# Second layer's heads: the output projection and the products with values issued ahead of the scores

**Trace summary.** The page is one execution under the profiler, slowest core; times in us unless marked ns, Lnnn a source line. Parts: engine busy times, 40 slices in busy tenths (PEclk is TensorE's granted clock), DMA queues, the critical chain, the costliest instruction groups (busy, mean ns, idle before and its releaser), DMA issues.

```text
span 739.8 us, 9045 instructions
## 1 busy us (share of the span) xinstructions
PE 712.0 (96%) x3418; PEld 368.7 (50%) x3418; DVE 218.4 (30%) x765; ACT 143.7 (19%) x387; POOL 20.4 (3%) x38
## 2 busy tenths in 40 slices
PE   9999999999999998999999999999999999998995
PEld 8875546433333332335888866646433333332331
DVE  0256546312101210205001388536312101210205
ACT  0106602211101110100101278602211101110100
POOL 1210000000000000001100000000000000000000
PEclk9999999999999999999999999999999999999998
DMA  8993147999999999998985330147999999999992
GB/s 328 411 423 139 36 192 274 351 431 425 430 426 427 429 429 427 425 379 314 384 315 201 114 115 2 23 205 287 351 431 427 428 429 425 427 430 429 426 375 77
DMA packets 33003, 240.38 MB, mean 325 GB/s; under 512 B 2640, under 2 KB 4992, under 8 KB 21056
## 3 DMA queue, kind: packets, MB, share of 16 engines
q1 hardware_dynamic: 31296, 232.86, 77.3%
q0 software_dynamic: 1376, 4.84, 1.7%
q10 hardware_dynamic: 288, 2.10, 0.7%
HBM read 236.64 MB, written 3.15 MB: 324 GB/s over the span
## 4 chain that ended last, share of the span: by engine, by line
PE 82%; DMA 10%; DVE 6%; issue 1%; ACT 0%; SPq 0%; DVEq 0%
PE bank L938 38%; DMA tokens<-in_moe_w 9%; PE bank L1221 7%; PE bank L838 7%; PE bank L957 6%; PE bank L1071 3%; PE bank L1051 2%; PE bank L891 2%; PE bank L1360 1%; PE bank L1239 1%; PE bank L1297 1%; PE bank L986 1%; PE bank L1124 1%; PE bank L1305 1%; DVE work L2012 1%; PE bank L1173 1%
## 5 line engine op out<-in xcount | busy, mean ns | idle before, releaser
L938 PE MATMUL bank<-weight_slots,work 128*64 128x512 f32 x960 | 210.4, 594 | 1.9 <-DVE work L1832 1.1
L938 PEld LDWEIGHTS bank<-weight_slots,work 128*64 128x64 f32 x960 | 68.5, 137 | 138.8 <-issue 137.2
L938 PE MATMUL bank<-work 128*64 128x512 f32 x448 | 130.1, 601 | 6.5 <-DMA tokens<-in_moe_w 5.4
L1386 ACT ACTIVATE work<-bank 128x256 f32<-128x256 f32 (+5 forms) x104 | 48.7, 494 | 248.6 <-PE bank L991 152.5
L938 PEld LDWEIGHTS bank<-work 128*64 128x64 f32 x448 | 40.4, 139 | 91.3 <-issue 89.7
L1825 DVE TENSOR_TENSOR work<-work,bank 128x512 f32<-128x512 f32 x16 | 11.0, 688 | 217.5 <-PE bank L938 217.5
L938 PE MATMUL bank<-tokens,work 128*64 128x512 f32 x128 | 59.5, 620 | 0.0
L838 PE MATMUL bank<-weight_slots,work 128*128 128x512 f32 x128 | 59.4, 603 | 0.0
L1221 PE MATMUL bank<-tokens,weight_slots 128*128 128x256 f32 x256 | 55.7, 379 | 0.0
L957 PE MATMUL bank<-work 128*128 128x512 f32 x112 | 53.8, 606 | 0.0
L1221 PEld LDWEIGHTS bank<-tokens,weight_slots 128*128 128x128 f32 x256 | 48.6, 190 | 6.8 <-issue 0.2
(11 more groups left out here) (205 smaller groups left out, 630.4 us busy)
## 6 DMA issues: line engine op xcount, KB each, us to landing
weight_slots<-in_moe_w SPq DMA_DIRECT2D x52, 2048.0 KB, 21.8
work<-in_moe_w SPq DMA_DIRECT2D x28, 2048.0 KB, 23.8
tokens<-in_moe_w SPq DMA_DIRECT2D x6, 2048.0 KB, 29.0
weight_slots<-in_moe_w SPq DMA_DIRECT2D x16, 512.0 KB, 11.1
weight_slots<-in_moe_w SPq DMA_DIRECT2D x8, 1024.0 KB, 33.0
weight_slots<-in_nsa_w_in SPq DMA_DIRECT2D x4, 2048.0 KB, 18.8
weight_slots<-in_mla_w_o SPq DMA_DIRECT2D x2, 2048.0 KB, 32.8
weight_slots<-in_nsa_w_o SPq DMA_DIRECT2D x2, 2048.0 KB, 15.2
```

The source lines that it names most:

```text
L938: ins = pe.matmul(out[CAP * x:CAP * (x + 1), :], src(x, k), ws[x][:, k, cols], start=(k == 0), stop=(k == chunks - 1))
L1386: return act.activation(out, in_, ACT.Copy)
```

**Timings so far.**

- time, median of 3: 740.41 us (740.0 to 743.3)
- the profiled execution's own time: 741.65 us
- its span: 739.8 us
- PE busy: 712.0 us (96%)
- DVE busy: 218.4 us (30%)
- ACT busy: 143.7 us (19%)
- stretch 449.44 to 455.33 us (one turn of the loop): PE / DVE / ACT busy: 5.89 / 5.12 / 5.18 of 5.89 us
- stretch 455.33 to 461.22 us (the next turn): PE / DVE / ACT busy: 5.89 / 4.92 / 5.17 of 5.89 us
- granted TensorE clock in both stretches: 1.00

**Computes.**

```python
def nsa_mixer(x, w_in, w_phi_k, w_phi_v, cmp_pos, w_o):
    ...
    def attend(args):
        ...
        sc = where(vis_c, q·k_cmp * scale - slopes * dist_c, NEG_INF)   # compressed keys
        p_c = softmax(sc) * any(vis_c);  o_c = p_c @ v_cmp
        ...
        sc = where(dist_s >= 0, q·k_sel * scale - slopes * dist_s, NEG_INF)
        p_s = softmax(sc);  o_s = p_s @ v_sel                          # selected blocks
        ...
        sc = where(vis_w, q·k_w * scale - slopes * dist_w, NEG_INF)
        p_w = softmax(sc);  o_w = p_w @ v_w                            # window
        return g[0] * o_c + g[1] * o_s + g[2] * o_w
    ...
    return o.reshape(b, s, h * d) @ w_o
```

**Patch.** In the loop over pairs, the turns for pairs 0 and 1 stay as they are. From the third turn on, TensorE gets the projection of pair `i - 2` first, then the products with values of pair `i - 1`, then the scores of pair `i + 2`, then the transposes of pair `i`. Before, the scores of pair `i + 2` came first. No instruction is added or removed, and the order on the other engines is the same.

```diff
             for i in range(HEAD_PAIRS):
-                if i + 2 < HEAD_PAIRS:
+                if i < 2:
                     nsa_scores(i + 2)
                 if i == 0:
                     fill(selected_values(1, (6, 7)), "vs")
-                if i >= 2:
-                    project("nsa", 0, 0, (i - 2,))
                 if i == 1:
                     for src in ("pcT", "vrep", "vs", "vwg0", "vwg1"):
                         drained(pe, src)
+                if i >= 2:
+                    project("nsa", 0, 0, (i - 2,))
                 if i:
                     values_of(i - 1)
+                if 2 <= i < HEAD_PAIRS - 2:
+                    nsa_scores(i + 2)
                 probs_T(i)
             values_of(HEAD_PAIRS - 1)
             rest_of_projection("nsa", 1, "x3T")
```

**Effect.** Change in run time: +0.56%.

| | before | with the change |
|---|---|---|
| median of 9 executions each, side by side | 743.30 us (739.78 to 745.0) | 746.54 us (744.95 to 748.44) |
| ratio, 95% interval | | 1.0056 (1.0034 to 1.0078) |
| the profiled execution's own time / span | 741.65 / 739.8 us | 747.38 / 745.5 us |
| granted TensorE clock, whole span | 0.990 | 0.992 |

The kernel became slower by 0.56%, which on the base of 743.3 us is 4.2 us (2.5 to 5.8). This ratio is that of the means, 746.65 and 742.49 us; the medians in the table lie 3.24 us apart. The median of 740.41 us from which the prediction started came from three executions of the same program; six more moved it to 743.3 us. One of twelve executions of the first kernel under "Experiments" was in a slower state, 1233.31 us at a granted clock of 0.557, and is left out of that kernel's ratio.

A forecast was written before the change was run, and what follows sets the result against it. The prediction took TensorE to set the pace in the second layer's heads. It added 0.34 us for the third turn and 3.7 us of later waits, 4.0 us in all, to 740.41 us: 744.4 us, range 742.4 to 746.2.

The forecast's parts named there:

- the base: Whole kernel before the change: a median of 740.41 us, from which the prediction started.
- The sum of 4.0 us: Second layer's heads: 0.34 us lost in the third turn plus 3.7 us of later waits.
- The first turn: Third turn of the heads' loop: projection starts near 443.89 us where scores started at 443.55, 0.34 us lost.
- Four waits of 0.92 us, 3.7 us in all: Turns for pairs 3 to 6: TensorE waits before each projection, a loop of 6.81 us against its 5.89.
- Everything after the heads moves along: Last transposes, rest of the projection and expert weights: they hang on the heads' end and move with it.
- ScalarE had slack: Heads' loop: ScalarE's exponentials of a pair end before VectorE wants them; no size given.

The follow-up runs named there:

- the first kernel under "Experiments": The changed kernel with VectorE's copy of nsa_o moved ahead of its reads of the scores; median 741.28 us, ratio 0.9979 to the kernel before.

**Why the prediction was right about the mechanism and wrong about the time.**

**The main cause.** From the third turn on TensorE first issues the projection of pair i - 2, which needs VectorE's copy of that pair's output. In VectorE's order this copy stands behind its reads of the scores of pair i + 1, which TensorE now writes late in the turn, behind projection and values. So scores, reads, copy, projection, values and the next scores form a loop of 6.92 us, against turns of 5.89 us that TensorE did without a wait before. TensorE waits 0.96 us ahead of four projections and 1.05 us ahead of the first. With nothing but that copy moved ahead of the reads, these waits vanish and the kernel takes 741.28 us, ratio 0.9979 (0.9964 to 0.9994) to the kernel before, against 1.0056 (1.0034 to 1.0078) with the change. With the copy moved the other way, 2.34 us later, the waits grow from 0.96 to 3.30 us.

**The step that failed: the base.** The prediction added 4.0 us for the heads to 740.41 us and gave 744.4 us, with a range of 742.4 to 746.2; measured were 746.54 us. The 740.41 was the median of three executions. Over nine, side by side with the changed kernel, the kernel before had a median of 743.3 us, with single times from 739.78 to 745.0, and in a later session 742.31 us. The sum of 4.0 us did not cause the miss: with the 4.58 us that the heads really grew by, the old base gives 745.0 us, still inside the range and 1.5 us under the measured time. The range had room for an error of the sum, not for the base's own scatter, of which the three times given (740.0 to 743.3) already showed 3 us. As a ratio the forecast was 744.4 / 740.41 = 1.0054, and 1.0056 was measured. That closeness is in part luck, since the sum was 0.6 us short of what the trace shows and the interval of the measured ratio is 3.3 us wide.

Part of the base's scatter is visible in the two traces: the changed kernel began the scores of pair 1 at 431.13 us and the kernel before at 429.69, 1.44 us apart in code that is the same. In the first 50 us of the changed kernel's run the granted clock was 0.97 and not 1.00, and the weight products of line 1071, at 25 to 55 us, took 25.1 us and not 23.4. The kernel before had a dip of its own, 0.97 between 250 and 300 us, where the changed kernel had 1.00.

**The first turn: right.** Foreseen were 0.34 us lost there, because the copy ends later than the last read that the scores had waited for. The trace has the projection at 445.38 us. Shifted by the 1.44 us, the scores of before would stand at 443.55 + 1.44 = 444.99: 0.39 us lost.

**Four waits of 0.92 us, 3.7 us in all: right in kind, short in size.** The prediction put the loop at 6.81 us and took off 5.89 us for a turn. The turns are 6.89, 6.91, 6.92 and 6.92 us long. The stretch from scores to projection was put at 3.87 us and is 3.98: the first read starts 1.28 us after the scores (456.48 - 455.20), where 1.17 had been taken from an earlier pair, whose scores do not follow the products with values. And the last of the four turns took only 5.79 us before (467.01 - 461.22), as the turn behind it begins without scores. So the four turns grew by 27.64 - 23.46 = 4.18 us (from 445.38 to 473.02 now, from 443.55 to 467.01 before). The idle time of 0.96 us that the rows show is less than what a turn grew by, because TensorE's own work now fills 5.93 to 5.96 us of it. With the 0.39 us of the first turn this makes 4.57 of the 4.58 us by which the heads grew, where the sum said 4.0.

**Everything after the heads moves along: right.** From the rest of the projection to the end, 262.1 us before and 261.8 us after. The experts' stage did not take up the delay. ScalarE had slack, as foreseen: no product with values waits for it in the changed kernel's turns.

**Where the wait went.** The change did remove its target, the 0.66 us that TensorE waited ahead of the scores of pair 4 for VectorE to empty the score banks. The Trainium skill, "Perfetto Trace Analysis", section "Optimization Strategy", advises to find which semaphore a gap waits on and to make that dependency start sooner. Here the trace agrees: the order that issues other work into the gap costs 4.58 us of heads, and the order that also lets the copy start sooner gains 1.51 us.

**What to carry to other kernels.**

Before moving work ahead on one engine, follow what that work waits for on the other engine, with everything that stands before it in that engine's order, and sum the whole loop back to the moved instruction: slack on the other engine turns into a wait per turn once the loop exceeds the turn. If it does, move the producer on the other engine too, here one copy ahead of eight reads. Give a forecast as a difference or ratio, and widen the range of the absolute time by the scatter of the base, here 5 us between the fastest and slowest of nine executions.

**What the runs showed of the hardware.**

Waits of 0.96 us in every turn left TensorE's granted clock at 1.00. With VectorE's copy moved behind the scaling of the probabilities, waits of 3.30 us in turns of 10.8 to 12.2 us brought its mean down to 0.75 to 0.84, which lies between its two levels, 1.2 GHz (0.50) and 2.4 GHz (1.00). The two matmuls of a projection then took up to 2.08 us, where they took 1.12, and some 10.4 of the 26.7 us by which the heads grew are this slower clock and not waiting. The Trainium skill, "TensorE: Matmul & The Clock Gate", section "What's actually happening", says that the throttled state is the default and activity releases it; within the heads the traces agree: the clock was 0.82 over the heads in the run with the long waits and 1.00 in the five other kernels. Elsewhere it dipped without such waits: it was 0.84 between 425 and 437 us with the copy ahead of the reads, where TensorE was busy for 11.52 of the 12 us, and 1.00 there in the kernel before. What sets off those short dips stays open.

The order of TensorE's groups is itself worth a little. With no wait in any, a turn of scores, projection, values, transposes takes 5.89 us, as does one of projection, scores, values, transposes, and a turn of projection, values, scores, transposes takes 5.70 us with the same instructions. The projection that follows transposes takes 1.02 us where the one behind scores takes 1.12, and the first two products with values take 0.59 us behind the projection and 0.70 behind scores. So the group behind the scores, if it is one of these two, takes 0.1 us more; why was not examined.
